# One decoder layer on eight cores: the first chunk pair's seven products in another order, and one weight piece split after, not before, a gated product

## The edit

In the first pair the products go in the order A11, A12, S1, S2, A22, S3, S4, on the three banks of the other pairs, and S4 no longer has banks of its own, there or in the last set; `combine_apart` and the eight filling matmuls are gone. GpSimd instead of VectorE makes the low parts of S4. The loads of x and of the raw weights are issued in another order, the host lays `x_t` out otherwise, and of each token part both halves are split before the weight part. In the second stage, ahead of the high part of the last but one group's gated product, both engines split the weights up to one piece less (on VectorE the limit falls from `AHEAD` to `AHEAD - 1`, on ScalarE too); that piece is split behind it.

```diff
@@ -400,14 +400,13 @@
 
         N_SETS, N_PROD, N_SUMS = 2 * FI, 14 * FI, 8 * FI
         A11, A12, S1, S2, A22, S3, S4 = range(7)
-        B_ORDER = (A11, A12, S4, S1, S2, A22, S3)
-        ORDER = [(s, j) for j in B_ORDER for s in range(2)]
+        ORDER = [(s, j) for j in range(7) for s in range(2)]
         for g in range(2, N_SETS, 2):
             ORDER += [(g, A11), (g, A12)] + [(g - 1, S4)] * (g > 2) + [(g, j) for j in (S1, S2, A22, S3)]
             ORDER += [(g + 1, A11), (g + 1, A12), (g, S4)] + [(g + 1, j) for j in (S1, S2, A22, S3)]
         ORDER.append((N_SETS - 1, S4))
         AT = {product: n for n, product in enumerate(ORDER)}
-        SUM_ORDER = [(0, S1), (0, S2), (0, S4), (1, S1), (1, S2), (1, S4), (0, S3), (1, S3), (2, S1), (2, S2), (2, S3)]
+        SUM_ORDER = [(0, S1), (0, S2), (1, S1), (1, S2), (0, S4), (1, S4), (0, S3), (1, S3), (2, S1), (2, S2), (2, S3)]
         for g in range(2, N_SETS, 2):
             SUM_ORDER += [(g, S4), (g + 1, S1), (g + 1, S2), (g + 1, S3), (g + 1, S4)]
             SUM_ORDER += [(g + 2, j) for j in (S1, S2, S3) if g + 2 < N_SETS]
@@ -453,15 +452,15 @@
         B_FROM = {S1: BF[S1], S2: BF[A22], A22: BF[A22], S3: BF[S3]}
         TWO = [slice(0, 2), slice(2, 4)]
         T_OPS = {S1: 0, S3: 2, S2: 4, A22: 6}
+        B_ORDER = (A11, A12, S1, S2, A22, S3, S4)
 
         def xt_in(a, t, q):
             return sem(f"x_or_slot_in{2 * (2 * t + a) + q}"), 16
 
-        def load_xt(sp, a, t, *qs):
-            for q in qs or range(2):
+        def load_xt(sp, a, t):
+            for q in range(2):
                 k, c = slice(4 * a + 2 * q, 4 * a + 2 * q + 2), slice(HALF * t, HALF * t + HALF)
-                src = x_t[2 * (2 * t + a) + q].rearrange("p (k n) -> p k n", k=2)
-                sp.dma_start(X[:, k, c], src).then_inc(xt_in(a, t, q)[0], 16)
+                sp.dma_start(X[:, k, c], x_t[k, :, c].rearrange("k p n -> p k n")).then_inc(xt_in(a, t, q)[0], 16)
 
         def load_raw(sp, s, f):
 
@@ -479,15 +478,14 @@
             sp.dma_start(DRAW, w_ffn_in[6 * i + 4 + f]).then_inc(sem("fd_in"), 16)
 
         def start_sync(sp):
-            load_xt(sp, 0, 0, 0)
             load_raw(sp, 0, 0)
-            load_xt(sp, 0, 0, 1)
+            load_xt(sp, 0, 0)
             load_raw(sp, 1, 0)
             load_xt(sp, 1, 0)
             load_raw(sp, 0, 1)
+            load_xt(sp, 0, 1)
             load_raw(sp, 1, 1)
             load_xt(sp, 1, 1)
-            load_xt(sp, 0, 1)
 
         def ffn_sync(sp):
             load_down(sp, 0, 0)
@@ -526,10 +524,11 @@
                 pool.wait_ge(sem("f_hi"), at(s, j) + 1)
                 nc.gpsimd.tensor_tensor(*a_lo_ops(s, j), ALU.subtract).then_inc(sem("f_split"), 1)
 
-        def a_lo_first(dve, s, j):
-
-            dve.wait_ge(sem("f_hi"), at(s, j) + 1)
-            nc.vector.tensor_tensor(*a_lo_ops(s, j), ALU.subtract).then_inc(sem("f_split"), 1)
+        def a_lo_first(dve, j):
+
+            for s in range(2):
+                dve.wait_ge(sem("f_hi"), at(s, j) + 1)
+                nc.vector.tensor_tensor(*a_lo_ops(s, j), ALU.subtract).then_inc(sem("f_split"), 1)
 
         def d_hi(act, i, f):
             act.wait_ge(sem("fd_in"), 16 * (2 * i + f + 1))
@@ -560,20 +559,16 @@
                 b_hi(act, j, 0)
                 b_hi(act, j, 1)
 
-            b_hi(act, A11, 0)
             a_hi(act, 0, A11)
-            b_hi(act, A11, 1)
+            token_hi(A11)
             a_hi(act, 1, A11)
             a_hi(act, 0, A12)
             token_hi(A12)
             a_hi(act, 1, A12)
-            token_hi(S4)
             copy(act, 0, 0)
+            a_hi(act, 0, S1)
+            token_hi(S1)
             copy(act, 1, 0)
-            a_hi(act, 0, S4)
-            a_hi(act, 1, S4)
-            token_hi(S1)
-            a_hi(act, 0, S1)
             a_hi(act, 1, S1)
             for dst, src in ((b_col, b_cols), (bif_col, b_if), (cw_col, conv_w), (cb_col, conv_b),
                              (bf_col[0:H_A, :], b_forget)):
@@ -592,7 +587,10 @@
             a_hi(act, 0, S3)
             a_hi(act, 1, S3)
             copy(act, 1, 1)
+            token_hi(S4)
             d_hi(act, 0, 0)
+            a_hi(act, 0, S4)
+            a_hi(act, 1, S4)
 
             act.wait_ge(sem("t_op"), 8)
             act.wait_ge(sem("b_lo"), 2 * B_ORDER.index(S4) + 2)
@@ -663,44 +661,33 @@
                 b_lo(dve, j, 0)
                 b_lo(dve, j, 1)
 
-            b_lo(dve, A11, 0)
-            a_lo_first(dve, 0, A11)
-            b_lo(dve, A11, 1)
-            a_lo_first(dve, 1, A11)
-            a_lo_first(dve, 0, A12)
+            token_lo(A11)
+            a_lo_first(dve, A11)
             token_lo(A12)
-            a_lo_first(dve, 1, A12)
+            a_lo_first(dve, A12)
             sum_1_2(dve, 0)
-            sum_4(dve, 0)
-            token_lo(S4)
-            sum_1_2(dve, 1)
-            sum_4(dve, 1)
-            a_lo_first(dve, 0, S4)
-            a_lo_first(dve, 1, S4)
             both(t1_op)
             token_lo(S1)
-            a_lo_first(dve, 0, S1)
-            a_lo_first(dve, 1, S1)
+            sum_1_2(dve, 1)
+            a_lo_first(dve, S1)
             both(t3_op)
             both(t2_op)
+            sum_4(dve, 0)
             token_lo(S2)
-            a_lo_first(dve, 0, S2)
-            a_lo_first(dve, 1, S2)
+            sum_4(dve, 1)
+            a_lo_first(dve, S2)
             both(t4_op)
             combine(dve, 0, 0)
+            token_lo(A22)
+            a_lo_first(dve, A22)
             combine(dve, 1, 0)
-            token_lo(A22)
-            a_lo_first(dve, 0, A22)
-            a_lo_first(dve, 1, A22)
             sum_3(dve, 0)
             sum_3(dve, 1)
             token_lo(S3)
-            a_lo_first(dve, 0, S3)
-            a_lo_first(dve, 1, S3)
+            a_lo_first(dve, S3)
+            token_lo(S4)
             hidden(dve, 0, 0)
             hidden_lo(dve, 0, 0)
-            combine_apart(dve, 0)
-            combine_apart(dve, 1)
             combine(dve, 0, 1)
             combine(dve, 0, 2)
             combine(dve, 1, 1)
@@ -728,11 +715,8 @@
             i, w = s // 2, s % 2
             _, b, c = PS[3 * w:3 * w + 3]
             to = UP if w else GATE
-            dve.wait_ge(sem("f_mm"), at(s, (A12, S1, A22, S4 if 0 < i and s < N_SETS - 1 else S1)[m]) + 1)
+            dve.wait_ge(sem("f_mm"), at(s, (A12, S1, A22, S4)[m]) + 1)
             dve.wait_ge(sem(f"f_copy{w}"), 3 * i + (1, 3, 3, 3)[m])
-            if m == 3 and (i == 0 or s == N_SETS - 1):
-
-                dve.wait_ge(sem("f_apart"), 3 if i else w + 1)
             if m == 0:
                 ins = nc.vector.tensor_tensor(to[:, 0, 0, :], to[:, 0, 0, :], b, ALU.add)
             elif m == 1:
@@ -744,15 +728,6 @@
                 ins = nc.vector.tensor_tensor(to[:, 0, 1, :], to[:, 0, 1, :], c, ALU.add)
             ins.then_inc(sem(f"f_comb{w}"), 1)
 
-        def combine_apart(dve, s):
-
-            i, w = s // 2, s % 2
-            dve.wait_ge(sem("f_mm"), at(s, S4) + 1)
-            dve.wait_ge(sem(f"f_copy{w}"), 3 * i + 2)
-            to = UP if w else GATE
-            bank = PS[0 if i else 6 + w]
-            nc.vector.tensor_tensor(to[:, 0, 1, :], to[:, 0, 1, :], bank, ALU.add).then_inc(sem("f_apart"), 1)
-
         def hidden(dve, i, q):
             f, h = QUADS[q]
             dve.wait_ge(sem("f_silu"), 4 * i + q + 1)
@@ -778,7 +753,9 @@
             beside()
             d_lo(pool, 0, 0)
 
-            pool.wait_ge(sem("f_split"), 14)
+            pool.wait_ge(sem("f_split"), 2 * S4)
+            a_lo(pool, 0, S4)
+            a_lo(pool, 1, S4)
             a_lo(pool, 2, A11, A12)
             d_lo(pool, 0, 1)
             a_lo(pool, 2, S1)
@@ -864,22 +841,16 @@
                     if j == S2 or j == S3:
 
                         pe.wait_ge(sem(f"f_copy{w}"), 3 * i + (1 if j == S2 else 2))
-                    apart = j == S4 and (i == 0 or s == N_SETS - 1)
-                    if s == N_SETS - 1 and j == S4:
-
-                        pe.wait_ge(sem("f_copy0"), 3 * FI)
-                    elif j == A22 or j == S4 and i:
+                    if j == A22 or j == S4:
 
                         pe.wait_ge(sem(f"f_comb{w}"), 4 * i + (1 if j == A22 else 2))
                     bank = PS[3 * w + {A11: 0, S2: 0, S3: 0, A12: 1, A22: 1, S1: 2, S4: 2}[j]]
-                    if apart:
-                        bank = PS[0 if i else 6 + w]
                     wh, wl, _ = a_part(s, j)
                     for k in range(4):
                         if s == 0 and k % 2 == 0:
                             pe.wait_ge(sem("b_lo"), 2 * B_ORDER.index(j) + k // 2 + 1)
                         c = slice(k * P, k * P + P)
-                        first = k == 0 and (j not in (S2, S3, S4) or apart)
+                        first = k == 0 and j not in (S2, S3, S4)
                         nc.tensor.matmul(bank, wh[:, c], BH[j][:, k, :], start=first, stop=False, skip_group_check=True)
```

(14 more changed lines are left out.)

## The program it belongs to

```python
def swiglu(x, wg, wu, wd):
    return (jax.nn.silu(x @ wg) * (x @ wu)) @ wd

for i in range(DEPTH):                                   # DEPTH = 1
    x = layer_norm(ALPHA * x + 0.5 * swiglu(x, wg[i, 0], wu[i, 0], wd[i, 0]))    # first stage
    x = layer_norm(ALPHA * x + token_mix(x, ...))                                # mLSTM and attention
    x = layer_norm(ALPHA * x + 0.5 * swiglu(x, wg[i, 1], wu[i, 1], wd[i, 1]))    # second stage
    x = layer_norm(ALPHA * x + sigmoid(x @ w_ple_gate[i] + b) * (p[i] @ w_ple[i]))
```

## Baseline

| | before |
|---|---|
| median of 3 runs | 1306.89 us |
| profiled execution | 1305.84 us, span of its slowest core 1304.1 us |
| spans of the eight cores | 1279.8 to 1304.1 us |
| granted TensorE clock | 0.962 to 0.987 of full |
| busy share: PE, PEld, DVE, ACT, POOL | 96%, 79%, 61%, 38%, 28% |

### Its profile

The page is one execution under the profiler, slowest core; times in us unless marked ns, Lnnn a source line. Parts: engine busy times, 40 slices in busy tenths (PEclk is TensorE's granted clock), DMA queues, the critical chain, the costliest instruction groups (busy, mean ns, idle before and its releaser), DMA issues.

```text
span 1304.1 us, 14325 instructions; the slowest of 8 cores (1279.8 to 1304.1 us)
## 1 busy us (share of the span) xinstructions
PE 1247.6 (96%) x5723; PEld 1036.4 (79%) x5723; DVE 797.0 (61%) x890; ACT 501.8 (38%) x639; POOL 360.4 (28%) x218
## 2 busy tenths in 40 slices
PE   6989999999999999999998999899999998999986
PEld 4778888888888888888876888888878887868865
DVE  6863535464555546464639839954155559889867
ACT  4523232323232323223232243420035558867654
POOL 0134234434353525344333023311132220000001
PEclk9888889999999999999999999899999999999989
DMA  6611111111111202111114011106132228999992
GB/s 210 178 49 49 49 49 49 50 49 49 65 50 48 82 17 81 44 54 49 49 57 123 17 50 65 33 33 161 35 112 97 98 85 251 319 344 301 343 334 108
DMA packets 29910, 139.63 MB, mean 107 GB/s; under 512 B 3718, under 2 KB 4102, under 8 KB 21140
## 3 DMA queue, kind: packets, MB, share of 16 engines
q1 hardware_dynamic: 28804, 133.91, 31.6%
q10 hardware_dynamic: 1040, 4.80, 1.3%
HBM read 138.13 MB, written 0.52 MB: 106 GB/s over the span
## 4 chain that ended last, share of the span: by engine, by line
PE 78%; DVE 10%; DMA 5%; ACT 3%; issue 2%; SPq 0%; POOL 0%; ACTq 0%; DVEq 0%
PE banks L373 11%; PE banks L374 11%; PE banks L375 11%; PE banks L884 10%; PE banks L883 10%; PE banks L885 10%; PE banks L367 4%; DMA mixer<-in_w_own 3%; PE banks L1414 2%; DVE x_transposed L344 2%; PE banks L369 2%; DVE segments L344 1%; DMA x_and_later<-in_x_t 1%; PE banks L1468 1%; PE banks L1422 1%
## 5 line engine op out<-in xcount | busy, mean ns | idle before, releaser
L939 DVE SCALAR_TENSOR_TENSOR x_and_later<-banks,x_and_later 128x512 f32<-128x512 f32 x176 | 120.0, 689 | 83.0 <-PE banks L375 82.8
L527 POOL TENSOR_TENSOR segments<-sums,segments 128x512 fp32r<-128x512 f32 x80 | 116.5, 1461 | 152.5 <-ACT segments L518 152.5
L373 PE MATMUL banks<-mixer_parts 128*128 128x512 f32 x368 | 147.3, 400 | 8.4 <-issue 2.4
L883 PE MATMUL banks<-x_transposed,segments 128*128 128x512 f32 x352 | 141.2, 401 | 11.5 <-DVE segments L532 11.3
L374 PE MATMUL banks<-mixer_parts 128*128 128x512 f32 x368 | 146.1, 397 | 0.0
L375 PE MATMUL banks<-mixer_parts 128*128 128x512 f32 x368 | 146.1, 397 | 0.0
L216 POOL TENSOR_TENSOR segments<-raw,segments 128x1024 fp32r<-128x1024 f32 x32 | 79.2, 2494 | 234.9 <-ACT segments L211 234.9
L884 PE MATMUL banks<-x_transposed,segments 128*128 128x512 f32 x352 | 140.7, 400 | 0.0
L885 PE MATMUL banks<-x_transposed,segments 128*128 128x512 f32 x352 | 140.6, 399 | 0.0
L546 POOL TENSOR_TENSOR mixer_parts<-mixer,mixer_parts 128x1024 fp32r<-128x1024 f32 x22 | 56.9, 2586 | 239.1 <-ACT mixer_parts L542 239.1
L883 PE MATMUL banks<-mixer_parts,segments 128*128 128x512 f32 x264 | 106.2, 402 | 3.1 <-DVE segments L532 3.1
(11 more groups left out here) (261 smaller groups left out, 2522.4 us busy)
## 6 DMA issues: line engine op xcount, KB each, us to landing
mixer<-in_w_own SPq DMA_DIRECT2D x34, 1024.0 KB, 13.7
raw<-in_w_ffn SPq DMA_DIRECT2D x42, 512.0 KB, 3.6
own_weights<-in_w_own SPq DMA_DIRECT2D x21, 1024.0 KB, 13.2
raw<-in_w_split SPq DMA_DIRECT2D x33, 512.0 KB, 3.8
mixer<-in_w_ffn SPq DMA_DIRECT2D x24, 512.0 KB, 4.4
raw<-in_w_own SPq DMA_DIRECT2D x11, 1024.0 KB, 12.2
x_and_later<-in_x_t SPq DMA_DIRECT2D x8, 512.0 KB, 12.4
x_and_later<-in_x_nat ACTq DMA_DIRECT2D x2, 2048.0 KB, 11.4
```

The lines of the kernel that those rows point to most:

```text
L373: nc.tensor.matmul(ps, lh, rh, start=start, stop=False)
L527: nc.gpsimd.tensor_tensor(*a_lo_ops(s, j), ALU.subtract).then_inc(sem("f_split"), 1)
L883: nc.tensor.matmul(bank, wh[:, c], BH[j][:, k, :], start=first, stop=False, skip_group_check=True)
L939: nc.vector.scalar_tensor_tensor(out=xs, in0=down_ps(o), scalar=0.5 / ALPHA, in1=xs, op0=ALU.mult, op1=ALU.add).then_inc(sem("f_down_evac" ...
```

## Expected

VectorE was taken to set the pace at the start, TensorE to be the limit from A22 on. 1306.9 - 1.3 (start) - 1.7 (tail) = 1303.9 us, leaned to 1303 us for the spread of repeats; range 1289 to 1311 us in 8 of 10 cases.

## Measured

Faster: a run takes 1.0% less time than it did.

| | before | after |
|---|---|---|
| median of 16 runs | 1306.17 us (1290.3 to 1445.22) | 1286.32 us (1284.97 to 1340.76) |
| ratio after to before | | 0.9898, 95% interval 0.9868 to 0.9929 |
| profiled execution | 1305.84 us | 1286.31 us |
| spans of the eight cores | 1279.8 to 1304.1 us | 1276.3 to 1284.5 us |

The kernel is 1.0% faster in this measurement. The medians lie 19.9 us apart, the ratio says 13.3 us (0.0102 x 1306.17): runs in which one die was disturbed are left out of every ratio here, and the ratio is not one of medians. The kernel before scatters even without those: three of its runs took 1290.3, 1290.57 and 1291.4 us, most others 1302 to 1307 us. The kernel after took 1284.97 to 1289.12 us in 15 of 16 runs.

A forecast was written before the change was run, and what follows sets the result against it.

The forecast's parts named there:

- the sign: Whole kernel: faster, likeliest 1303 us; faster by over 2% 0.02, within 2% 0.96, slower by over 2% 0.02.
- The start: First pair: first matmul near 13.7 us, not 10.0; S2 near 37, not 41; 2.0 minus 3.3, about 1.3 us gained.
- the waits of the first down products: First pair: TensorE's waits of 1.4 and 1.9 us, for GpSimd and for the separate banks, mostly go.
- The last set: S4 waits about 1.4 us for S1's bank; down products behind it waited 1.8 us anyway: no change.
- The tail: Near the end of the second stage: gated product's low part starts about 4 us sooner, only about 1.7 us kept.
- that second wait: Near the end: the next transposition waits for the last group's gated product, which still needs both weight pieces split.
- The theory: Follow-up theory: S2 of the first pair starting at full clock, with VectorE, ScalarE and loads busy, brings the 0.81 stretch.

## Afterwards

### Why the prediction was partly right: the sign held, the size came from the clock

**The main cause.** The measured 1.0% is for the most part a stretch of 160 us in which TensorE is granted 0.81 of its clock. In the profiled execution before, six of eight cores have it from 46 to 206 us; there a core does 591 matmuls where a core without it does 683, and it ends the first stage at 711.0 us against 691.6 us, 19.4 us later. In the profiled execution after no core has it, and the mean clock of each core stays at 0.980 to 0.989 in 15 of the 16 runs. That the three runs of the kernel before at 1290.3 to 1291.4 us are runs without the stretch is likely, since that is what the spans of its two spared cores come near to (1279.8 and 1289.5 us), but their clocks were not recorded. Against them the kernel after, at 1286.3 us, is 4 to 5 us faster; the other 15 to 16 us of the distance between the medians are then the stretch.

**It is no lasting property of the change.** Within the first measurement it is more than the luck of single runs: 15 of 16 runs after are without the stretch and probably 3 of 16 before. But either the change kept it away under the conditions of that measurement, or the conditions changed between the runs, whose order is not on record. Run again beside the kernel before, the changed kernel had the same stretch on six cores, a second one near the end on all eight, and took 1316.5 us against 1319.4 us, ratio 1.0067 (0.9996 to 1.0137). Cores with an equal mean clock differed by 1 us the one way to 2 us the other. With the part in the second stage undone it took 1302.7 us in a series where the kernel before took 1303.1 us, ratio 0.9999 (0.9981 to 1.0017).

**The start.** The prediction had VectorE set the pace, the first matmul later and the waits of the first down products gone, 1.3 us gained. These steps held: the first matmul came at 11.8 to 13.1 us (13.7 predicted), S2 at 35.0 to 37.2 us (37), and the waits of 1.4 and 1.9 us went. A wait of 1.6 to 3.3 us came in their place, before S4 of the first pair; the prediction had such a wait only for the last set. The gain is measured only roughly. The first addition of a down product into x starts at 70.9 us after and 73.8 us before (medians of eight cores), but by then six of the eight cores before had been at 0.81 for 28 us. The core before with the highest clock starts it at 72.3 us and ends the first stage at 691.6 us, 1.4 and 2.1 us behind the medians after (70.9 and 689.5 us). So the start brought some 1 to 3 us, and the predicted 1.3 us may be right.

**The last set.** S4 waiting for the read of S1's bank was to change nothing, and that held. On all eight cores after, TensorE waits 1.6 us there, and the wait of 1.8 us that the down products behind it had before is gone. From the first to the last addition of a down product into x it is 619.3 and 619.8 us on the two cores before without the stretch, and 618.3 to 620.0 us on the eight cores after.

**The tail.** The prediction gave 1.7 us to splitting one weight piece less ahead of the gated product. That step failed. TensorE waits 1.58 us and not 4.89 us for the low part, and then 4.90 us for the last group's gated product, which needs both weight pieces split as before. The prediction named that second wait, and still kept a gain. From the first gated product to the end it is 114.7 us after and 114.3 us before. When only this part was put back in the changed kernel, TensorE of core 6 made that transposition at 1273.87 us without waiting; with the change it made it at 1274.13 us after a wait of 1.88 us. The piece that is no longer split ahead of the low part is split behind it, 2.2 us of VectorE, and so stands in front of the last gated product instead. In a repeat on chip 2, on cores whose clock was at 0.81 near the end, the time from the first gated product to the end was 121.0 to 123.3 us with the change and 119.7 to 120.2 us with only this part put back. So the term was not a gain of 1.7 us but nothing in the first measurement and a loss of some 1 to 3 us in the repeat.

**The sum.** 1306.9 - 1.3 - 1.7 = 1303.9 us left out the term that decided. The prediction's rows show the granted clock only up to 45 us, the page before shows a row of digits 8 in the slices behind it, and the prediction took that clock as given for both kernels. The predicted 1303 us lies 17 us above the measured median, which is 2.7 us below the range; by the ratio, 0.9898 x 1306.9 = 1293.6 us, it is inside. That is luck as far as the priced steps go: they were worth 1 to 3 us, and the rest came from the clock. The range owed its lower part to the spread of the kernel before, whose reason the prediction did not look up: one look at the clock of all cores (0.962 to 0.967 on six, 0.980 and 0.987 on two) would have shown it.

**What sets the stretch off is open.** The theory was that it follows when all cores restart at full clock while VectorE, ScalarE and the loads are busy. It fell twice. With the restart held back so that it came at half clock (0.57), all eight cores still went to 0.81 some ten microseconds later. In the kernel after, run again unchanged, the stretch began on four cores at 22 to 23 us, before that restart. With the gap before the restart filled by matmuls, two cores restarted at full clock at 35.1 and 35.8 us and had no stretch there, though the other six were at 0.81 already. A weaker form is left: where the restart was held back, the full clock was back at 47 to 50 us, and the stretch came 6 to 8 us behind that. That the loads' activity takes part was tried by moving one load, in a series without the long stretch, and stays undecided. So it is shown that the kernel before lost the time to the stretch and the kernel after did not; that the change kept it away is not shown, and the repeat shows that it does not do so in general.

The Trainium skill, in Part 1 of "TensorE: Matmul & The Clock Gate", tells of a peak-current limiter that takes a whole die to 13/16 of the clock once three of its cores run dense matmuls and holds it while the load lasts. The level agrees with the rows (0.81). The rest does not fit the profiled execution before: cores 4 and 5 had the stretch while 6 and 7 of the same die did not, and it ended at 206 us with TensorE busy for the whole of the next 160 us at clock 1.00.

### What to carry to other kernels

Before a difference of a per cent is put down to an edit, compare the granted clock of every core, and cores of equal clock with each other: here that turns 13 to 20 us into 2 or less. A start that is reordered should be judged where the paths meet again (the end of the first stage), and a wait that was taken away by where the next one stands: freeing TensorE for one product gains nothing when the step behind it waits for the same chain of weight pieces. A piece that is split later only moves in front of the next product. A result that hangs on a stretch of lower clock has to be measured in more than one series.

### What the runs showed of the hardware

- A long stretch at 0.81 of TensorE's clock lasts 159 to 163 us when it starts early, counted from its start to its end with the spells at half clock inside it (30 cores of five executions; 46 to 206 us in the kernel before). In the kernel before, dense matmuls go on behind it at 1.00 for over 400 us. The late stretches that ended before the kernel did, starting at 1087 to 1116 us, last as long, and so does one on two cores of one execution that starts at 716 us.
- It hits cores in pairs: 0 and 1, 2 and 3, 4 and 5, 6 and 7 had it or were spared together in every profiled execution, across the two dies.
- In one series, on chip 0, it came as many short stretches in four kernels: 27 to 57 us at 0.81 before 300 us, 15 to 91 us from there to 1080 us and 91 to 121 us after it on each core. The sum costs about as much as a long one: the kernel before took 1303.1 us there and 1306.2 us in the first measurement.
- At 0.81 the matmul rate is 0.87 of the full one and not 0.81: from 100 to 200 us, with TensorE busy all the time on both, core 2 of the kernel before does 383 matmuls at 0.81 and core 7 does 442 at 1.00. What else bounds the rate at full clock is not shown.
